# State-space stage: skip term and sum of the directions' inter-chunk terms on VectorE in f32 instead of on TensorE

### Which function is being tuned?

```python
y_intra = jnp.einsum('bcijgr,bcjgrp->bcigrp', scores[..., None] * decay, vc)
y_inter = jnp.einsum('bign,bgrpn->bigrp', q_ch, s) * jnp.exp(a_ch)[..., None]   # per direction
...
return yc_f + flip(yc_b), yl_f + flip(yl_b)                                     # y_ssd: both directions summed
...
ys = y_ssd + p['ssd_D'].reshape(SSD_GROUPS, SSD_HPG)[:, :, None] * x_ssd        # skip term
ys = (ys.reshape(b, L, SSD_INNER) * jax.nn.silu(z)).reshape(b, L, SSD_GROUPS, SSD_NORM_GROUP)
ys = (ys * lax.rsqrt(jnp.mean(ys * ys, axis=-1, keepdims=True) + EPS)).reshape(b, L, SSD_INNER)
```

### Which lines change?

TensorE no longer makes the skip term: the four matmuls with diag(D) go, and so do their weights `Dd`. VectorE scales the inter-chunk terms into an f32 tile (`gf`), adds both directions to a bf16 `gi` of half the width, and TensorE transposes that with two matmuls instead of four, ahead of the score products. After the output is complete, VectorE adds D times the convolved x to it (`skip_sum`, two operations to an f32 tile `yd`), and the gate reads `yd` from SBUF instead of the PSUM bank. The masked scores of the next chunk now stand between `skip_sum` and the gate.

```diff
@@ -884,7 +884,6 @@
             S32 = [sb("SS%d" % i, [128, 2, 256], F32, ph) for i in range(2)]
             Sm = sb("Sm", [128, 2, 256], F32, ph)
             stm = [sb("stm%d" % i, [128, 4, 384], BF16, ph) for i in range(3)]
-            Dd = [sb("Dd%d" % i, [128, 2, 2, 128], BF16, ph) for i in range(2)]
             xw = [sb("xw%d" % i, [128, 2, 256], BF16, ph) for i in range(3)]
             Er = [sb("Er%d" % i, [80, 2, 4, 256], BF16, ph) for i in range(2)]
             El = [sb("El%d" % i, [80, 2, 2, 256], BF16, ph) for i in range(2)]
@@ -893,7 +892,9 @@
             Dec = [sb("Dec%d" % i, [128, 2, 512], F32, ph) for i in range(2)]
             Ds = [sb("Ds%d" % i, [128, 4, 128], F32, ph) for i in range(2)]
             Ms = [sb("Ms%d" % i, [128, 4, 128], BF16, ph) for i in range(3)]
-            gi = [sb("gi%d" % i, [128, 512], BF16, ph) for i in range(2)]
+            gf = sb("gf", [128, 512], F32, ph)
+            gi = [sb("gi%d" % i, [128, 256], BF16, ph) for i in range(2)]
+            yd = sb("yd", [128, 2, 128], F32, ph)
             e2 = [sb("e2_%d" % i, [128, 2, 256], F32, ph) for i in range(3)]
             sq = [sb("sq%d" % i, [128, 2, 256], BF16, ph) for i in range(2)]
             rin = [sb("rin%d" % i, [128, 256], F32, ph) for i in range(2)]
@@ -985,7 +986,7 @@
                 def load_cv(p):
                     g, t0 = p // 8, 256 + (p % 8) * 256
                     if p >= 4:
-                        sp.wait_ge(*ct.at("ymm", 2 * (p - 4) + 1))
+                        sp.wait_ge(*ct.at("Dd", 2 * (p - 4) + 1))
                     sp.wait_ge(*ct.landed("cst", 4 * g + 3, 0))
                     sp.wait_ge(*ct.landed("cst", 4 * g + 3, 1))
                     sp.dma_start(out=cvt[p % 4][:], in_=cv_d[g, :, :, t0:t0 + 256].rearrange("k p t -> p k t")).then_inc(*ct.slot("cvl", p % 4, p))
@@ -1066,7 +1067,7 @@
                 def inter(m):
                     g, c = m // 16, m % 16
                     if m > 0:
-                        pe.wait_ge(*ct.at("gi", m - 1))
+                        pe.wait_ge(*ct.at("Dhi", "gi", m - 1))
                     if c == 0:
                         pe.wait_ge(*ct.at("Scopy", g, 16))
                     lt = cvt[(m // 2) % 4][:, 3, (m % 2) * 128:(m % 2 + 1) * 128]
@@ -1087,24 +1088,17 @@
                     if m % 2 == 0:
                         pe.wait_ge(*ct.landed("xsl", m // 2))
                     if m > 0:
-                        pe.wait_ge(*ct.at("e2", m - 1))
-                    if m % 16 == 0:
-                        pe.wait_ge(*ct.at("Dd", m // 16))
+                        pe.wait_ge(*ct.at("Dd", m - 1))
                     pe.wait_ge(*ct.at("Ms", min(m + 1, NCH - 1)))
+                    pe.wait_ge(*ct.at("gi", m))
                     for k in range(2):
-                        for part in range(2):
-                            pe.matmul(bank(6)[:, k * 128:(k + 1) * 128], lhsT=Dd[(m // 16) % 2][:, k, part, :], rhs=cvt[(m // 2) % 4][:, k, o:o + 128],
-                                      start=(k == 0 and part == 0), stop=False, skip_group_check=True)
+                        pe.matmul(bank(6)[:, k * 128:(k + 1) * 128], lhsT=gi[m % 2][:, k * 128:(k + 1) * 128], rhs=identb[:],
+                                  start=(k == 0), stop=False, skip_group_check=True)
                     for k in range(2):
                         for rr in range(2):
                             r = 2 * k + rr
-                            pe.matmul(bank(6)[rr * 64:(rr + 1) * 64, k * 128:(k + 1) * 128], lhsT=xst[(m // 2) % 3][:, m % 2, r * 64:(r + 1) * 64],
-                                      rhs=Ms[m % 3][:, r, :], start=False, stop=False, skip_group_check=True)
-                    pe.wait_ge(*ct.at("gi", m))
-                    for k in range(2):
-                        for d in range(2):
-                            ins = pe.matmul(bank(6)[:, k * 128:(k + 1) * 128], lhsT=gi[m % 2][:, d * 256 + k * 128:d * 256 + (k + 1) * 128], rhs=identb[:],
-                                            start=False, stop=(d == 1), skip_group_check=True)
+                            ins = pe.matmul(bank(6)[rr * 64:(rr + 1) * 64, k * 128:(k + 1) * 128], lhsT=xst[(m // 2) % 3][:, m % 2, r * 64:(r + 1) * 64],
+                                            rhs=Ms[m % 3][:, r, :], start=False, stop=(rr == 1), skip_group_check=True)
                     ins.then_inc(*ct.step("ymm", m))
 
                 def project(x):
@@ -1248,10 +1242,16 @@
                 def scaled_inter(m):
                     g, c = m // 16, m % 16
                     dve.wait_ge(*ct.at("inter", m))
+                    if m >= 1:
+                        dve.wait_ge(*ct.at("gi", m - 1))
+                    dve.tensor_tensor(out=gf[:].rearrange("p (d r q) -> p d r q", d=2, q=64), in0=bank(4).rearrange("p (d r q) -> p d r q", d=2, q=64),
+                                      in1=ecum[:, :, 2 + c, g * 4:g * 4 + 4].unsqueeze(3).broadcast_to([128, 2, 4, 64]), op=ALU.mult).then_inc(*ct.step("Dhi", "gi", m))
+
+                def summed_inter(m):
+                    dve.wait_ge(*ct.at("Dhi", "gi", m))
                     if m >= 2:
                         dve.wait_ge(*ct.at("ymm", m - 2))
-                    dve.tensor_tensor(out=gi[m % 2][:].rearrange("p (d r q) -> p d r q", d=2, q=64), in0=bank(4).rearrange("p (d r q) -> p d r q", d=2, q=64),
-                                      in1=ecum[:, :, 2 + c, g * 4:g * 4 + 4].unsqueeze(3).broadcast_to([128, 2, 4, 64]), op=ALU.mult).then_inc(*ct.step("gi", m))
+                    dve.tensor_tensor(out=gi[m % 2][:], in0=gf[:, 0:256], in1=gf[:, 256:512], op=ALU.add).then_inc(*ct.step("gi", m))
 
                 def step_state(g, s):
                     q = 17 * g + s
@@ -1284,25 +1284,24 @@
                     c1 = (510, 512, 512, 512, 258)[b]
                     dve.tensor_copy(out=acc[u % 2][:, 512 * b + c0:512 * b + c1], in_=ring_bank(("d", u, b))[:, c0:c1]).then_inc(*ct.step("tap", u, b, 4))
 
-                def skip_weights(g):
-                    if g >= 2:
-                        dve.wait_ge(*ct.at("ymm", 16 * (g - 1) - 1))
+                def skip_sum(m):
+                    g, o = m // 16, (m % 2) * 128
+                    dve.wait_ge(*ct.at("ymm", m))
+                    dve.wait_ge(*ct.at("sc", min(m + 2, NCH - 1)))
+                    if m >= 1:
+                        dve.wait_ge(*ct.at("e2", m - 1))
                     for k in range(2):
-                        dve.tensor_scalar(out=Dd[g % 2][:, k, 0, :], in0=identb[:], scalar1=vecs[:, V_D + 2 * g + k:V_D + 2 * g + k + 1], scalar2=None, op0=ALU.mult).then_inc(*ct.step("Dhi", g, k))
-                    dve.wait_ge(*ct.at("Dhi", g, 1))
-                    for k in range(2):
-                        ins = dve.scalar_tensor_tensor(out=Dd[g % 2][:, k, 1, :], in0=identb[:], scalar=vecs[:, V_D + 2 * g + k:V_D + 2 * g + k + 1],
-                                                       in1=Dd[g % 2][:, k, 0, :], op0=ALU.mult, op1=ALU.subtract)
-                    ins.then_inc(*ct.step("Dd", g))
+                        ins = dve.scalar_tensor_tensor(out=yd[:, k, :], in0=cvt[(m // 2) % 4][:, k, o:o + 128], scalar=vecs[:, V_D + 2 * g + k:V_D + 2 * g + k + 1],
+                                                       in1=bank(6)[:, k * 128:(k + 1) * 128], op0=ALU.mult, op1=ALU.add)
+                    ins.then_inc(*ct.step("Dd", m))
 
                 def gate(m):
                     p, o = m // 2, (m % 2) * 128
-                    dve.wait_ge(*ct.at("ymm", m))
-                    dve.wait_ge(*ct.at("sc", min(m + 2, NCH - 1)))
+                    dve.wait_ge(*ct.at("Dd", m))
                     dve.wait_ge(*ct.at("sz", m // 4, 1))
                     if p >= 3:
                         dve.wait_ge(*ct.at("yo", p - 3))
-                    dve.tensor_tensor(out=e2[p % 3][:, :, o:o + 128], in0=bank(6)[:, 0:256].rearrange("p (k t) -> p k t", k=2), in1=sz[(m // 4) % 2][:, :, (m % 4) * 128:(m % 4 + 1) * 128],
+                    dve.tensor_tensor(out=e2[p % 3][:, :, o:o + 128], in0=yd[:], in1=sz[(m // 4) % 2][:, :, (m % 4) * 128:(m % 4 + 1) * 128],
                                       op=ALU.mult).then_inc(*ct.step("e2", m))
 
                 KEPT = (((), (), ()), ((), (), ()), ((0,), (), ()), ((1, 2), (3,), (4,)))
@@ -1310,11 +1309,11 @@
                     u = (n + 32) // 4
                     kept = [[(u, b) for b in part] if 0 <= u < 32 else [] for part in KEPT[n % 4]]
                     if 0 <= n - 1 < NCH:
-                        gate(n - 1)
+                        skip_sum(n - 1)
                     if 0 <= n + 1 < NCH:
                         m_product(n + 1)
-                    if n % 16 == 12 and 0 <= n // 16 + 1 < 8:
-                        skip_weights(n // 16 + 1)
+                    if 0 <= n - 1 < NCH:
+                        gate(n - 1)
                     for x in kept[0]:
                         keep_conv(*x)
                     if n % 4 == 0 and 0 <= u < 32:
```

(2 more changed lines are left out.)

### What did one profiled run look like?

The page is one execution under the profiler, slowest core; times in us unless marked ns, Lnnn a source line. Parts: engine busy times, 40 slices in busy tenths (PEclk is TensorE's granted clock), DMA queues, the critical chain, the costliest instruction groups (busy, mean ns, idle before and its releaser), DMA issues.

```text
span 2063.2 us, 36028 instructions; the slowest of 8 cores (2046.8 to 2063.2 us)
## 1 busy us (share of the span) xinstructions
PE 1820.1 (88%) x10592; PEld 956.2 (46%) x10592; DVE 909.7 (44%) x1446; ACT 955.1 (46%) x1437; POOL 834.6 (40%) x838
## 2 busy tenths in 40 slices
PE   4679999999999659999999999999888199999996
PEld 1324444444444545555555555555555044434442
DVE  2336656676566213555555555555554011111122
ACT  3225454455454204557676766666677011222212
POOL 0010441513505002666757676767695100012246
PEclk9689999999999569999999999999988599999999
DMA  7821233132310035877675757585563982172246
GB/s 239 196 69 33 47 64 47 44 63 40 72 21 32 21 66 91 129 120 122 124 128 110 129 117 129 111 127 111 118 109 75 130 161 32 41 218 58 52 111 236
DMA packets 389218, 203.28 MB, mean 99 GB/s; under 512 B 247142, under 2 KB 370022, under 8 KB 388903
## 3 DMA queue, kind: packets, MB, share of 16 engines
q1 hardware_dynamic: 312136, 165.20, 34.4%
q0 software_dynamic: 76896, 35.79, 14.9%
HBM read 141.80 MB, written 45.09 MB: 91 GB/s over the span
## 4 chain that ended last, share of the span: by engine, by line
PE 72%; issue 5%; DMA 5%; ACT 5%; POOL 4%; SPq 4%; DVE 3%; POOLq 0%; ACTq 0%; DVEq 0%
PE ps_all L1486 10%; PE ps_all L1140 9%; PE ps_all L405 6%; PE ps_all L1130 6%; PE ps_all L498 5%; PE ps_all L1147 5%; PE ps_all L423 5%; PE ps_all L1491 5%; SPq L1430 3%; PE ps_all L447 3%; PE ps_all L207 2%; PE ps_all L1052 2%; DMA s_wst<-w_mod 2%; PE ps_all L1106 1%; PE ps_all L1467 1%
## 5 line engine op out<-in xcount | busy, mean ns | idle before, releaser
L1140 PE MATMUL ps_all<-s_hT,s_wc 128*128 128x512 bf16 (+1 forms) x1280 | 268.2, 355 | 31.6 <-DMA s_wc<-w_in 22.6
L1486 PE MATMUL ps_all<-s_yB,s_wA 128*128 128x512 bf16 x1024 | 236.8, 385 | 48.2 <-DMA s_yB<-yr_scr 43.5
L1364 POOL TENSOR_TENSOR s_Sm<-s_SS,s_etot 128x512 f32<-128x512 f32 x128 | 133.4, 1042 | 152.1 <-DVE s_SS L1270 113.3
L1140 PEld LDWEIGHTS ps_all<-s_hT,s_wc 128*128 128x128 bf16 x1280 | 123.1, 98 | 131.8 <-issue 39.7
L1486 PEld LDWEIGHTS ps_all<-s_yB,s_wA 128*128 128x128 bf16 x1024 | 101.2, 99 | 174.0 <-issue 57.2
L1175 ACT ACTIVATE s_Dec<-ps_all 128x1024 f32<-128x1024 f32 x128 | 130.9, 1023 | 109.5 <-PE ps_all L1052 105.5
L1382 POOL TENSOR_TENSOR s_Ds<-s_Dec 128x512 f32<-128x512 f32 x128 | 162.0, 1267 | 42.3 <-ACT s_Dec L1175 41.8
L1130 PE MATMUL ps_all<-s_xcv,s_dgw 128*128 128x512 bf16 (+3 forms) x920 | 169.8, 331 | 2.6 <-DVE s_acc L1285 2.6
L1195 ACT ACTIVATE s_xcv<-ps_all 128x512 bf16<-128x512 f32 (+1 forms) x160 | 86.7, 542 | 169.6 <-PE ps_all L1140 169.4
L1519 ACT ACTIVATE s_sg<-ps_all 128x512 f32<-128x512 f32 x64 | 38.2, 597 | 267.2 <-PE ps_all L1491 267.2
L1356 POOL TENSOR_TENSOR s_xw<-s_stm,s_wsc 128x512 bf16<-128x512 bf16 x136 | 145.8, 1080 | 17.4 <-DMA s_stm<-cv_scr 17.4
(11 more groups left out here) (169 smaller groups left out, 3248.3 us busy)
## 6 DMA issues: line engine op xcount, KB each, us to landing
s_cvt<-cv_scr SPq DMA_DIRECT2D x64, 256.0 KB, 3.1
cv_scr<-s_cout SPq DMA_DIRECT2D x32, 448.5 KB
s_wst<-w_mod SPq DMA_DIRECT2D x6, 2048.0 KB, 14.8
s_xt<-x SPq DMA_DIRECT2D x16, 512.0 KB, 7.9
s_wr<-w_in POOLq DMA_DIRECT2D x8, 1024.0 KB, 9.4
yr_scr<-s_yg SPq DMA_DIRECT2D x64, 128.0 KB, 1.8
s_wc<-w_in POOLq DMA_DIRECT2D x32, 256.0 KB, 5.3
ysT_scr<-s_yo SPq DMA_DIRECT2D x64, 128.0 KB, 2.9
```

Source lines behind the costliest of these rows:

```text
L1140: ins = pe.matmul(ps[:, c0:w], lhsT=wc[u % 3][:, kc, :], rhs=hT[:, kc, t0 + c0:t0 + w], start=(kc == 0), stop=(kc == 7))
L1364: pool.tensor_tensor(out=Sm[:].rearrange("p d (r q) -> p d r q", q=64), in0=S32[(q - 1) % 2][:].rearrange("p d (r q) -> p d r q", q=64), i ...
L1486: ins = pe.matmul(bank(u % 2), lhsT=wA[q % 2][:, kc, f * 128:(f + 1) * 128], rhs=yB[tb][:, kc, :], start=(kc == 0), stop=(kc == 15))
```

### How long did it take before?

| | us |
|---|---|
| time, median of 3 runs | 2064.36 (2063.13 to 2352.03) |
| profiled execution, time | 2064.27 |
| its span, slowest core | 2063.2 |
| TensorE busy | 1820.1 (88%) |
| VectorE busy | 909.7 (44%) |
| ScalarE busy | 955.1 (46%) |
| GpSimd busy | 834.6 (40%) |
| masked scores `Ms` (VectorE, L1246), mean of 128 | 0.681 |
| scaled inter-chunk term `gi` (VectorE, L1253), mean of 128 | 0.688 |
| state sum `SS` (VectorE, L1270), mean of 128 | 0.680 |
| sum of decays `Ds` (GpSimd, L1382), mean of 128 | 1.267 |

### Did it help?

Slower: a run takes 1.4% more time than it did.

The changed kernel takes 2093.41 us (median of 4 runs, 2088.20 to 2096.17) against 2063.74 us for the kernel before in the same comparison: a ratio of 1.0136 with a 95% interval of 1.0116 to 1.0156. It is slower, by 28 us going by the ratio, where the forecast was 30 us faster.

What follows compares the result with a forecast made beforehand. The prediction took TensorE as the limit for 96 of 128 state-space chunk steps, with no engine full in the last 32. It summed 2064 - 42 + 8 = 2030, plus a few microseconds for ring banks freed later: 2034 us, range 2015 to 2060.

Steps and rivals of the forecast that it cites:

- Two skip sums per step: State-space stage, work added on VectorE per step: about 0.35 us each, priced by the weight operation of the same 128x128 shape.
- one sum of 256 columns: State-space stage, work added on VectorE per step: about 0.42 us, priced by the gate of that size.
- TensorE's outputs shorter by 0.44 us per step: State-space stage, TensorE per step: four skip matmuls removed (0.32 us) and two of four inter-chunk matmuls (0.12 us).
- still under TensorE, so nearly all 42 us stay: First 96 steps of about 6.4 us: VectorE goes from about 3.6 to 4.7 us, so TensorE's 42 us stay saved.
- 8 us of loss in the last 32 steps: Last 32 steps, about 3 us each: scores' eviction 0.3 us later on the chain between engines, only partly offset; 8 us lost.
- The rival that was named: VectorE's in-order queue frees banks and scores late; TensorE waits 0.7 us per step, about 2097 us; no separate chance given.

### Why was the prediction wrong?

The prediction was 2034 us (2015 to 2060); measured were 2093.4 against 2063.7 for the kernel before. Two of its steps failed: the added work of VectorE was priced without looking at the memories that it reads from, which turned the result into a loss, and the time taken from TensorE was expected to stay saved nearly whole, which it did not even where the first fault was mended.

**The main cause.** The change put two operations on VectorE that read both inputs from SBUF: the sum of the two directions' inter-chunk terms, and the gate, which had read one input from PSUM until then. Such an operation does not run at its pace while GpSimd works: the sum takes 0.42 us in the median, but 5.2 us once in seven of the eight groups of 16 chunks, where GpSimd runs five operations in a row, and TensorE then sits idle (2.52 us in the case looked at). With both operations given one input in PSUM instead, and one VectorE operation per step more, the kernel went from a ratio of 1.0136 to 0.9993 against the kernel before (from 2093.41 to 2060.86 us). So 1.4% is what the placement costs, the whole of the measured loss, although TensorE then has to wait for the gate as well. With nothing changed but the slot in which GpSimd issues one load, so that no row of GpSimd work piles up there, the longest sum fell from 5.246 to 1.409 us and the ratio to 1.0050.

The Trainium skill, page SBUF — State Buffer, section "Who interferes with whom", says that a VectorE instruction with two SBUF inputs contends with a GpSimd instruction that reads SBUF, through ports that the two share under an exclusive lock, so that one of them waits until the other is done. The trace agrees on who contends: the gate's longest is 0.426 us with one input in PSUM and 1.504 us with two in SBUF. The wait was longer than one instruction, though: five GpSimd operations, 1164.01 to 1169.72.

**Point by point.**

- Two skip sums per step on VectorE, "about 0.35 us each": right, 0.341 us measured. One input of theirs is in PSUM.
- On VectorE also "one sum of 256 columns, about 0.42 us by the gate of that size": this step failed. The price was taken from an operation of the same size, but with an input in PSUM; the sum has both in SBUF and took 0.795 us in the mean. The gate was not priced anew at all, and went from 0.424 to 0.736 us. Together these are 88 us of VectorE time that the forecast had at nothing, 128 times (0.375 + 0.312), and they come in pieces of up to 5 us, which TensorE cannot ride out. The trace of the kernel before had a warning: the convolution weights, made by VectorE from two SBUF inputs, take 0.856 us in the median and up to 3.512. Their line view, and one of them in the timeline with the GpSimd work around it:

```profile
L1276 DVE TENSOR_TENSOR s_dgw<-s_identb,s_vecs x32: 811/856/3512, 756.0 to 1456.0; 128x640 bf16<-128x640 bf16 x32
```

```profile
1205.82 1.27 POOL L1382 TENSOR_TENSOR s_Ds<-s_Dec 128x512 f32<-128x512 f32 x1
...
1206.49 3.51 DVE L1276 TENSOR_TENSOR s_dgw<-s_identb,s_vecs 128x640 bf16<-128x640 bf16 x1
...
1207.05 1.04 POOL L1356 TENSOR_TENSOR s_xw<-s_stm,s_wsc 128x512 bf16<-128x512 bf16 x1
1208.05 1.26 POOL L1393 TENSOR_TENSOR s_yo<-s_e,s_rin 128x512 bf16<-128x512 f32 x1
```

- TensorE's outputs shorter by 0.44 us per step, four skip matmuls and half of four transposes: a little high; 0.35 us by the start times (0.79 to 0.44). Half of the four transposes was put at 0.12 us, but the two that are left take 0.21. Over 96 steps 0.35 us are 33 us, not 42.
- VectorE is "still under TensorE, so nearly all 42 us stay": this step failed also without the stall. Without any added operation that reads two SBUF inputs, the time from slot 0 to slot 96 was 585.8 us against 599.5: 14 us stayed. TensorE was busy 25.6 us less there (541.0 to 566.6, means over the six cores whose traces hold every matmul), but idle 12.1 us more (45.2 to 33.1). Of this, 11.7 us are waits for ScalarE ahead of the projection and gate blocks (21.4 to 9.7). One such wait, first in the kernel before, then with both operations given one input in PSUM; the ACT line is the start of ScalarE's row of operations that TensorE waits for:

```profile
1141.64 0.60 ACT L1195 ACTIVATE s_xcv<-ps_all 128x512 bf16<-128x512 f32 x1 [1.14 <-PE ps_all L1140]
...
1143.79 1.46 PE L1140 MATMUL ps_all<-s_hT,s_wc 128*128 128x512 bf16 x6 [0.36 <-ACT s_rin L1217]
```

```profile
1108.87 0.60 ACT L1188 ACTIVATE s_xcv<-ps_all 128x512 bf16<-128x512 f32 x1 [1.14 <-PE ps_all L1133]
...
1111.01 1.67 PE L1133 MATMUL ps_all<-s_hT,s_wc 128*128 128x512 bf16 x7 [0.70 <-ACT s_rin L1210]
```

  From the start of this row of ScalarE to the matmul it is 2.15 us before and 2.14 us here: the outputs in between have become 0.33 us shorter, and TensorE waits 0.34 us longer. So in the slots of this kind nothing is saved (5.93 us from the score matmul behind one step's outputs to the next in both kernels), while others went from 5.39 to 5.06. The busy time of a long stretch says that VectorE has room, but TensorE waits by single steps, and here the one that frees its bank is ScalarE.
- 8 us of loss in the last 32 steps, where TensorE is not full: right in size for the added work. From slot 96 to slot 125 it was 109.2 us before, 117.3 without the stalls (+8) and 123.7 in the changed kernel (+14.5). These steps take 3.8 us before, not about 3.
- The rival that was named, a longer VectorE queue that makes TensorE wait 0.7 us in every step (2097 us), comes near the time, but not by its mechanism. A queue that was longer still, by 128 operations, gave 2076.11 us and, with the gate's input in PSUM too, a ratio of 0.9993. And the loss is not spread over the steps: of the sixteen intervals in a group, from one slot's score matmul to the next, the one from slot 12 to 13 grew by 2.64 us (5.81 to 8.45), and no other by more than 0.51.

What stays open: the 8 us of the last steps were not split between the length of VectorE's queue and the lower clock that TensorE is granted there. Nor was the kernel run with both placements in PSUM and GpSimd's load one slot later, or the kernel before with that load moved; by the intervals (5.68 us from slot 12 to 13 with the placements, 5.06 with the load moved) some 0.6 us per group may still be had, which is an estimate.

### What carries over to other kernels?

Price an operation by one that reads from the same memories, not only by one of the same size: on VectorE two SBUF inputs beside a busy GpSimd are another case than one in PSUM. Look at the longest duration of a group, not only at its mean, and at what the other engine does in that window; a line with 0.42 us in the median and 5.2 at its longest is a wait and no work. If work has to go to VectorE, leave one input in PSUM, or see to it that GpSimd has no backlog there. And before counting time taken off the busiest engine as saved, look in the timeline for what it waits for next: where that comes at the same time as before, the engine only waits longer.

### What did the runs show of the hardware?

- A VectorE operation with two SBUF inputs (the sum of the directions) that had started while a GpSimd operation ran ended behind the fifth of a gapless row, not behind the one that was running: 5.23 us for an operation of 0.42 us. The standing passes on: when the sum of the directions no longer read two SBUF inputs, the gate rose from a mean of 0.736 us to 0.917, with a longest of 4.840.
- GpSimd is slowed too: the product with the norm factor went from 1.273 to 1.405 us in the mean, the sum of decays from 1.267 to 1.306. GpSimd was busy 834.6 us before, 861.4 in the changed kernel and 834.5 without added operations of two SBUF inputs.
- A short wait of TensorE cost more than its length. From slot 0 to slot 96 the changed kernel left TensorE 14.9 us longer idle than the kernel without added operations of two SBUF inputs (60.1 to 45.2), and the same number of matmuls kept it busy 11.0 us longer (552.0 to 541.0; both are means over six cores). Stretches of the changed kernel, up to the end of the stall and behind it:

```profile
1162.00:1171.00 9.00, 6.53 (x46) 3.71 (x43) 7.52 (x6) 7.32 (x12) 7.58 (x7) 1.00 0.97 161
1171.00:1177.00 6.00, 5.63 (x32) 3.30 (x33) 4.05 (x11) 1.39 (x4) 2.85 (x2) 0.72 0.71 108
```

  The granted clock went from 1.00 to 0.72 of full speed (2.4 GHz) behind the idle time, a mean of the two levels 2.4 and 1.2 GHz; eight projection matmuls took 2.71 us at 1173.17 and 1.89 us at 1166.97. In the last steps the kernel without stalls, with fewer matmuls for TensorE, is granted 0.73 (1490 to 1586 us), and the kernel before 0.91 (1502 to 1594 us).
